# Even-layer attention: values of all pairs projected once, ahead of the first pair, with tokens as rows; head 1's probabilities divided on ScalarE

## The edit

The value projections leave the pairs. Eight new units `("values", c)` hold, for chunk c of the features, all 1024 value columns (one row of 4 KB per partition). Ahead of pair 0 PE multiplies them with the tokens as the stationary side, so that the result has tokens as rows: four banks (two token halves x two column halves) of 512 columns, 96 matmuls of 512 columns in place of 192 of 256. ACT copies them into `XH`, which is free then, and `mix` reads its pair's columns there. vT, vN, the value transposes and their copies are gone, a pair has four projections, and a step's order changes on PE, ACT and DVE. PE's eight steps and the cross steps are written out, no longer looped; ACT's and DVE's loop stays. In each even step the division of head 1's probabilities moves from DVE to ACT (`second_probs`); head 0's stays.

```diff
         for n in range(8):
             add(("mem", n), (n + 4) % SLOTS)
+        for c in range(DC):
+            add(("values", c), (c + 2) % SLOTS)
         for g in range(PAIRS):
-            for m in range(NBR + 2):
+            for m in range(NBR + 1):
                 add(("pair", 0, g, m), m)
...
+                for c in range(DC):
+                    load(0, 0, [U.at[("values", c)]], w_in[0][:, c:c + 1, (NBR + 1) * D:(NBR + 2) * D])
...
-                if m == 0 and norm is None:
-                    pe.wait_ge(S["third_read"], PAIRS if pair.cross else pair.g)
+                if pair.cross:
+                    pe.wait_ge(S["third_read"], PAIRS)
+                elif m == 1 and pair.g > 0:
+                    pe.wait_ge(S["third_read"], pair.g)
...
+            def values_unit(c):
+
+                w = split(0, 0, [U.at[("values", c)]], 1)
+                pe.wait_ge(s_nlo, DC * NORM_MIX0 + c + 1)
                 for t in range(TT):
+                    if c == 0:
+                        pe.wait_ge(s_me, 2 * t + 2)
+                    for hf in range(2):
+                        last = mm3(value_bank(t, hf), part(HS, A_, c, tok(t)), part(w, A_, 0, slice(hf * 512, (hf + 1) * 512)),
+                                   c == 0, c == DC - 1, skip_group_check=True)
...
                     if not now.cross:
                         project(nxt, 0)
-                        turn_values(now)
                         project(aft, 0)
...
-                p(0)
-                turn_values(now)
-                p(1)
+                p(0, 1, 2)
                 turn_probs(now, 0)
-                p(2, 3)
+                p(3)
                 turn_probs(now, 1)
                 scores(nxt)
-                p(4)
                 mix(now)
...
+                for c in range(DC):
+                    values_unit(c)
                 for m in range(first.mats):
-                    project(first, m, norm if m == 0 else None)
-                pe.wait_ge(s_me, 2 * 2)
+                    if m < 2:
+                        pe.wait_ge(s_vout, m + 1)
+                    project(first, m)
+                pe.wait_ge(s_vout, 2 * TT)
                 scores(first)
-                steps(pe, step)
+                for g in range(NPAIR):
+                    step(pair_at(0, g), *(pair_at(0, h) if h < NPAIR else None for h in (g + 1, g + 2)))
...
+            def second_probs(pair):
+
+                S = s_at[0]
+                act.wait_ge(S["summed"], 2 * pair.g + 2)
+                act.wait_ge(S["dve_rden"], 2 * pair.g + 2)
+                for t, (a, b) in enumerate(((0, P), (P, CAUSAL))):
+                    last = A(probs(pair, 1)[:, a:b], tmp[:, a:b], ACT.Copy, scale=rden[:, 1, t:t + 1])
+                last.then_inc(S["probs"], 1)
...
                     e(0)
-                    values()
                     h(0)
+                    exps(now, 1)
                     e(1)
-                    exps(now, 1)
                     h(1)
+                    e(2)
                     probsT(now, 0)
-                    e(2)
+                    second_probs(now)
                     h(2)
                     e(3)
                     probsT(now, 1)
                     h(3)
-                    e(4)
                     h(4)
```

More of the change, by code:

```diff
@@ L250, in __init__ @@
         self.kind = "cross" if self.cross else ("even", "odd")[l]
-        self.mats = 1 if self.cross else self.nbr + 2
+        self.mats = 1 if self.cross else (NBR + 1, 3)[l]
         self.gs = gs
@@ L448, in build @@
         s_hi, s_lo, s_used = map(sem, ("unit_hi", "unit_lo", "unit_used"))
-        names = ("evacuated", "turned_v", "values", "scores", "scores_read", "masked", "max", "exp",
+        names = ("evacuated", "scores", "scores_read", "masked", "max", "exp",
                  "added", "summed", "third_left", "third_read", "probs", "probs_turned", "probsT", "mixed", "mix_hi", "mix_lo", "dve_rden")
@@ L507, in score_columns, with value_bank @@
             return src.rearrange("p (b s) -> p b s", b=b1 - b0)
-        def value_bank(pair):
-            return ps[:, 5 if pair.l == 0 else 2, 0:SEQ]
+        def value_bank(t, hf):
+            return ps[:, ((3, 4), (2, 7))[t][hf], :]
         def one_bank(pair):
@@ L759, in _ @@
             mask_pair(0, 0, True)
-            u = U.at[("pair", 0, 1, NBR + 1)]
+            u = U.at[("pair", 0, 1, NBR)]
             mask_pair(1, 1, True)
@@ L863, in product, with project @@
                 last.then_inc(s_used, 1)
-            def project(pair, m, norm=None):
+            def project(pair, m):
                 S = s_at[pair.l]
@@ L957, in mix @@
                 elif pair.l == 0:
-                    pe.wait_ge(S["values"], pair.g + 1)
-                    v = vN[:, :, :]
+                    v = XH[:, :, pair.g * P:(pair.g + 1) * P]
                 else:
@@ L1000, in p @@
                             project(nxt, m)
-                if isinstance(now.g, int) and now.g >= LATE:
+                if now.g >= LATE:
                     ahead = {LATE: ((), (0,)), LATE + 1: ((1, 2), (3,)), LATE + 2: ((4, 5), (6,))}[now.g]
@@ L1113, in _ @@
                     norm_turn(NORM_MIX0, range(4 * (n - 3), 4 * (n - 3) + 4))
[L1114 to L1115 removed]
+            stream()
             norm_turn(NORM_FFN0)
@@ L1419, in evac @@
                     act.wait_ge(S["mixed"], 2 * pair.g - 1)
-                if not pair.cross and m == pair.nbr + 1 and not (isinstance(pair.g, int) and pair.g < 1):
-                    act.wait_ge(S["turned_v"], pair.g)
-                dst = qT[:, pair.par, m, :] if m < pair.nbr else kT[:, pair.par, :] if m == pair.nbr else vT[:, :]
+                dst = qT[:, pair.par, m, :] if m < pair.nbr else kT[:, pair.par, :]
                 nc.scalar.copy(dst, ps[:, pair.bank(m), 0:SEQ]).then_inc(S["evacuated"], 1)
@@ L1473, in e @@
                         evac((nxt, aft)[m], 0)
[L1474 to L1477, removed]
                 exps(now, 0)
@@ L1544, in step_odd, with values_out, stream @@
                     mix_hi(g)
-            def stream(done):
+            def values_out(t, hf):
+                if (t, hf) != (1, 1):
+                    act.wait_ge(s_vmade, 2 * t + hf + 1)
+                else:
+                    act.wait_ge(s_used, U.at[("values", DC - 1)] + 1)
+                nc.scalar.copy(XH[:, t, hf * 512:(hf + 1) * 512], value_bank(t, hf)).then_inc(s_vout, 1)
+            def stream():
                 act.sem_inc(s_at[0]["probsT"], 1)
                 a, b = pair_at(0, 0), pair_at(0, 1)
-                for m in range(done, a.mats):
+                for c in range(2, DC):
+                    hi(0, 0, [U.at[("values", c)]])
+                for m in range(3):
                     hi_mat(a, m)
+                for t in range(TT):
+                    for hf in range(2):
+                        values_out(t, hf)
+                hi_mat(a, 3)
                 for m in range(a.mats):
@@ L1580, in _ @@
                 hi(0, 0, [U.at[("mem", n)]])
-            for m in range(3):
-                hi_mat(pair_at(0, 0), m)
+            for c in range(2):
+                hi(0, 0, [U.at[("values", c)]])
             mem_out(1)
             act.wait_ge(s_scrw, 16)
-            stream(3)
+            stream()
             def half_copy(i, first, ns):
@@ L1941, in head_probs @@
                     dve.wait_ge(S["probs_turned"], n + 1)
+                if pair.kind == "even" and hh:
+                    return
                 for t, (a, b) in enumerate(((0, n0), (n0, n0 + SEQ))):
@@ L1955, in step @@
                     low(0)
-                    if isinstance(now.g, int) and now.g == LATE:
-                        head_probs(now, 1)
-                        low(1)
-                    else:
-                        low(1)
-                        head_probs(now, 1)
+                    head_probs(now, 1)
+                    low(1)
                     low(2)
-                    low(3)
                 else:
@@ L1982, in stream @@
                 dve.sem_inc(s_at[0]["mix_lo"], 1)
-                for m in range(pair_at(0, 0).mats):
+                for c in range(DC):
+                    lo(0, 0, [U.at[("values", c)]])
+                for m in range(NBR + 1):
                     lo_mat(pair_at(0, 0), m)
-                for m in range(pair_at(0, 1).mats):
+                for m in range(NBR):
                     lo_mat(pair_at(0, 1), m)
                 head_scores(pair_at(0, 0))
+                lo_mat(pair_at(0, 1), NBR)
                 steps(dve, step)
```

22 lines of the change are left out of this document (9 added, 13 removed).

## What the kernel has to compute

```python
h = rmsnorm(x, mixer_norm[i])
parts = split_cols(h @ even_w_in[j], [ATTN_W] * N_DIL + [ATTN_W, ATTN_W, CROSS_WIDTH])
mix = mixer_dilated(parts[:N_DIL], parts[N_DIL], parts[N_DIL + 1], rel_bias)
qc = parts[N_DIL + 2]
cross = cross_attention(qc, mem_n, w_mem_kv[i])
x = x + jnp.concatenate([mix, cross], axis=-1) @ w_out[i]
```

## Where the time went without the edit

| | before |
|---|---|
| median of 3 runs | 1534.47 us (1531.19 to 1534.48) |
| the profiled execution | 1534.58 us, its span 1532.8 us |
| PE busy | 1513.6 us, 99% |
| DVE busy | 1316.3 us, 86% |
| ACT busy | 1124.7 us, 73% |
| POOL busy | 95.3 us, 6% |
| first layer's attention | about 38 to 231 us |

### One profiled run, no edit

How to read it: one execution, slowest core, us unless ns; L and a number is a source line. 1 busy time by engine, 2 the same in 40 slices (tenths; PEclk the granted TensorE clock), 3 DMA queues, 4 the chain that set the end, 5 groups by cost and what they waited for, 6 DMA issues and landing times.

```text
span 1532.8 us, 25011 instructions
## 1 busy us (share of the span) xinstructions
PE 1513.6 (99%) x8132; PEld 1280.9 (84%) x8132; DVE 1316.3 (86%) x1783; ACT 1124.7 (73%) x1487; POOL 95.3 (6%) x70
## 2 busy tenths in 40 slices
PE   9999999999999999999999999999999999999997
PEld 8999978888898788888888888888888888888886
DVE  5788868777778879998998998998998998998997
ACT  6565566544557668788788888788788888878875
POOL 2422100000030000000000000000000000000000
PEclk9999999999999989999999999999999999999999
DMA  9944546666633579999999999999999999999992
GB/s 283 241 138 137 152 129 190 190 186 192 170 90 90 164 291 369 391 380 390 381 369 389 378 374 385 380 377 376 382 396 360 384 395 358 387 391 352 401 385 112
DMA packets 225973, 455.39 MB, mean 297 GB/s; under 512 B 12848, under 2 KB 119488, under 8 KB 225920
## 3 DMA queue, kind: packets, MB, share of 16 engines
q1 hardware_dynamic: 221712, 439.52, 79.5%
q0 software_dynamic: 4208, 15.22, 3.9%
HBM read 445.52 MB, written 9.18 MB: 297 GB/s over the span
## 4 chain that ended last, share of the span: by engine, by line
PE 93%; DVE 4%; ACT 1%; issue 1%; DMA 0%; SPq 0%; ACTq 0%; DVEq 0%
PE ps L815 26%; PE ps L817 26%; PE ps L816 26%; PE ps L1139 5%; PE ps L1141 3%; PE ps L1327 2%; PE ps L931 2%; PE ps L967 1%; PE ps L947 1%; DVE w_lo L1824 1%; PE ps L1269 0%; DMA big<-in_w_mem_kv 0%; DVE X L2030 0%; DVE small L1920 0%; DVE pr L2190 0%
## 5 line engine op out<-in xcount | busy, mean ns | idle before, releaser
L1824 DVE TENSOR_TENSOR w_lo<-big,w_hi 128x1024 fp32r<-128x1024 f32 (+1 forms) x830 | 977.6, 1217 | 121.4 <-ACT w_hi L1711 52.2
L1711 ACT CAST w_hi<-big 128x1024 fp32r<-128x1024 f32 x672 | 693.5, 1056 | 139.1 <-PE ps L817 135.5
L815 PE MATMUL ps<-w_hi,m_hi 128*128 128x512 f32 (+1 forms) x1008 | 392.6, 389 | 1.5 <-DVE w_lo L1824 1.3
L817 PE MATMUL ps<-w_hi,m_lo 128*128 128x512 f32 (+1 forms) x1008 | 389.7, 387 | 0.0
L816 PE MATMUL ps<-w_lo,m_hi 128*128 128x512 f32 (+1 forms) x1008 | 389.6, 386 | 0.0
L815 PEld LDWEIGHTS ps<-w_hi,m_hi 128*128 128x128 f32 x1008 | 189.5, 188 | 41.5 <-issue 4.3
L817 PEld LDWEIGHTS ps<-w_hi,m_lo 128*128 128x128 f32 x1008 | 189.5, 188 | 38.2
L816 PEld LDWEIGHTS ps<-w_lo,m_hi 128*128 128x128 f32 x1008 | 189.6, 188 | 36.9
L1364 ACT CAST w_hi<-big 128x1024 fp32r<-128x1024 f32 (+2 forms) x166 | 164.8, 1003 | 39.5 <-PE ps L817 32.4
L815 PE MATMUL ps<-w_hi,h_two 128*128 128x512 f32 (+1 forms) x464 | 182.1, 392 | 0.0
L817 PE MATMUL ps<-w_hi,h_two 128*128 128x512 f32 (+1 forms) x464 | 179.5, 387 | 0.0
(11 more groups left out here) (309 smaller groups left out, 1560.6 us busy)
## 6 DMA issues: line engine op xcount, KB each, us to landing
big<-in_odd_w_gate SPq DMA_DIRECT2D x112, 1024.0 KB, 7.3
big<-in_odd_w_up SPq DMA_DIRECT2D x112, 1024.0 KB, 7.7
big<-in_odd_w_down SPq DMA_DIRECT2D x112, 1024.0 KB, 7.6
big<-in_even_w_in SPq DMA_DIRECT2D x42, 512.0 KB, 4.3
big<-in_even_w_gate SPq DMA_DIRECT2D x22, 512.0 KB, 4.6
big<-in_even_w_up SPq DMA_DIRECT2D x22, 512.0 KB, 3.9
big<-in_even_w_down SPq DMA_DIRECT2D x22, 512.0 KB, 4.7
big<-in_w_out SPq DMA_DIRECT2D x20, 512.0 KB, 3.7
```

What stands on the lines that cost most here:

```text
L815: mm(dst, a[0], b[0], start=start, stop=False, **kw)
L817: return mm(dst, a[1], b[0], start=False, stop=stop, **kw)
L1711: nc.scalar.copy(w_hi[:, slot, :], ring[s][:, (u % 2) * UNIT:(u % 2 + 1) * UNIT]).then_inc(s_hi, 1)
L1824: return V.tensor_tensor(dst, src, lead.bitcast(F32), ALU.subtract)
```

## Expected

PE-bound (93% of the chain). First scores 71.99, first step 15.77, six steps of 16.11 to 184.42, last step 17.06: cross scores 201.48 against 199.04, about 2.5 us later; from 1534.47 that gives 1537.0 us, range 1532.0 to 1541.0.

## Measured

New time over old: 1.0035, so close to no change.

Over seven runs each, the changed kernel took 1538.14 us in the median (1537.62 to 1540.41) and the kernel before 1532.77 (1531.19 to 1534.48): a ratio of 1.0035, 95% interval 1.0025 to 1.0046, 5.4 us slower. The forecast of 1537.0 and its range hold that time. Its likeliest case, 2.5 us slower and within 0.3%, does not hold the change: it is 5.4 us, and 0.35% in the middle of an interval that reaches from 0.25 to 0.46%, so most likely just over that bound. That the forecast time lies only 1.1 us under the measured one is in part luck: it was built on a median of three runs of the kernel before, 1534.47, and over seven runs that kernel took 1.7 us less.

What follows compares the result with a forecast made beforehand.

Steps and rivals of the forecast that it cites:

- likeliest case: Whole kernel: forecast as worked out, about 2.5 us slower and within 0.3%, chance 0.58.
- PE's work and paces: PE in a step: 0.12 us per 256-column matmul, 0.228 per 512; own step 15.70, from 18.80 less 2.88 and 0.22.
- the 3.24 for scores, mix and change-overs: Term of PE's step: 182.48 to 191.36 plus 0.12, less two projections, read from the kernel before.
- The 0.62 from the second transposes to the scores: End of each step on PE: second transposes 0.33 plus key wait 0.29.
- The start: Layer's beginning: PE starts at 37.96, values take 21.89, four projections 11.52, key's copy 0.62; first scores at 71.99.
- that rival: Start: first values' load comes late, PE starts 1.5 late, 2.2 with copies behind it, 1539.2 us; chance 0.06.
- The path around PE: DVE-ACT chain from scores to query's copy: 12.61 against PE's 12.20, so PE waits 0.41 and a step is 16.11.
- The division hides on ScalarE: Head 1's division on ACT in each step: 0.68 us, hidden behind projection 3, fitting by 0.02.
- ScalarE becomes the bound: Rival, copy of projection 1 to key's copy: each 0.1 us beyond 0.70 costs 0.7; chance 0.18 with other step causes.
- The last step: Pair 7 to cross scores: 13.74 to first output unit, 2.84, 0.48, together 17.06 against 16.56; PE waits over 3 us.
- The 2.84 for the output unit: Last step: output projection unit on PE, 12 x 0.228 = 2.73 plus 0.11 where it follows transposes.
- what follows the attention: Behind the cross scores: same order, chain stays on PE, so the shift of about 2.5 us goes through.

Runs made afterwards that it cites:

- e11: e10 with the second head's division back on VectorE; 1530.19 us, ratio 0.9980 to the kernel before.
- e1: Changed kernel with ScalarE's copy of projection 1 (the query's) moved ahead of head 1's exponentials; 1535.21 us, ratio 1.0018 to the kernel before.
- e7: e6 plus, in every step, VectorE's first split of the next weights moved behind the first head's division; 1532.97 us, ratio 0.9998 to the kernel before.
- e5: Kernel before with only the second head's two divisions moved to ScalarE, behind the third projection's copy; 1539.59 us, ratio 1.0039.
- e3: Changed kernel with fourteen unused 512-column matmuls filling PE's long wait in the last step; 1538.25 us, ratio 1.0034 to the kernel before.
- e9: Same kernel as e3, run and profiled again; 1537.02 us, ratio 1.0036 to the kernel before.
- e2: Changed kernel with VectorE's two splits for output columns 3 and 4 moved behind head 0's division in the last step; 1536.62 us, ratio 1.0019 to the kernel before.
- e10: e7 with, in the last step, the second head's weighting on VectorE ahead of three splits instead of behind; 1528.77 us, ratio 0.9980 to the kernel before.
- e6: Changed kernel with the edits of e1 and e2 together; 1534.62 us, ratio 1.0008 to the kernel before.
- e4: Changed kernel with head 1's division back on VectorE, values ahead kept; 1539.29 us, ratio 1.0043 to the kernel before.

## Review

### Why the prediction missed its likeliest case

Every number is the changed kernel's trace against the prediction's own steps.

- *PE's work and paces: right within 0.16 a step.* The values run at 0.228, the steps have 15.54 us of PE's own work (e11) against 15.70 worked out. What was too long is the 3.24 for scores, mix and change-overs: the projection between scores and mix took 3.06 there (165.85 to 168.91), of which only 2.88 was taken off, and the change-over of 0.18 went with it. The 0.62 from the second transposes to the scores, part of it an estimated wait of 0.29, is 0.63 in e11 (181.86 to 182.49), where no wait is listed. These are rows of PE's timeline in the kernel before:

```profile
165.85 0.39 PE L815 MATMUL ps<-h_two,w_hi 128*128 128x256 f32 x1
...
168.91 0.43 PE L967 MATMUL ps<-pts,vN 128*64 128x256 f32 x1
```

- *The start: right, 0.28 better.* First scores at 71.71 against 71.99. The first values begin at 37.67, not at 37.96, and were not late, so that rival is out.
- *The path around PE is the bound in a step: right in mechanism, short by 0.21.* 16.33 against 16.11 (and 16.03 against 15.77 in the first), 1.5 us in all. Scores to VectorE's read took 2.31 or 2.38 instead of 2.26 (87.74 to 90.05, 169.32 to 171.70), from the sum to the exponentials 0.06 passed that had no term (180.09 to 180.15), and the projection behind the wait took 2.98 to the transposes (182.09 to 185.07), 0.10 over the 2.88, the change-over that the prediction gave only to an output unit behind transposes. The copy to PE took 0.40, as worked out (181.69 to 182.09). e1 and e7 show the chain as it was drawn: take the exponentials or one split out of it, and steps shrink by 0.36 and then 0.33, to within 0.1 of PE's work.
- *The division hides on ScalarE: right here, 0.70 against 0.68.* Two ACTIVATEs of 128 and 256 columns stand 0.70 in the queue (183.53 to 184.23). The Trainium skill, "ScalarE: Activation LUTs", what ACT_TABLE_LOAD costs, gives an ACTIVATE a fixed part, a part for each pointer operand, 0.833 ns an element and an overlap of consecutive ones, by which the two come to 0.69 (an estimate from its figures, with one pointer operand each and the overlap taken off each); the trace agrees. The rival "ScalarE becomes the bound" did not occur in this kernel, and e5 shows what it would have cost: 6 us, by the order of the queue rather than by its length.
- *The last step: this is the step that failed.* It had 13.74 us to the first output unit, then 2.84, then 0.48. Measured are 13.91, then 4.91 (199.60 to 204.51), then 0.42. "PE waits over 3 us here" stood there and was right at 3.30; what such a wait does to the clock was not priced. The 2.84 for the output unit is the mis-sized term: of the 2.07 that it lacks, 2.0 us is the granted clock of 0.50, as e3 and e9 show by filling the wait.

The sum of the misses, -0.28 + 0.26 + 1.29 + 2.18, is 3.45, which is 204.93 less 201.48. And what follows the attention kept the shift, as forecast: 5.9 at the addition to X in the first layer, and 5.9 at 554.2 and 560.1 us.

The forecast took the order on VectorE and ScalarE as given, rightly for this kernel. With four moves in that order (e1, e2, e7, e10) the changed kernel becomes 4.0 us faster than the kernel before.

### What to carry to other kernels

- When work is taken out of the bound engine's loop, the cover of every chain beside it goes too. Write down the chain from one set of scores to the next; it is the new step if it is the longer one, and an instruction in it that nobody needs yet (a split, exponentials ahead of a copy) costs time until the next longest chain is met: here 1.5 us of exponentials and 1.1 us of split, moved away, gave 0.36 and 0.33 a step.
- A wait of PE of 2 or 3 us can have two prices, the wait and the lower clock behind it. Price both, and judge such an edit by landmarks in the trace as well as by medians, since the clock varies from run to run elsewhere.
- On an in-order queue an instruction costs its wait as well as its length: 0.7 us of division with a wait of 1.33 ahead of it, on an engine that had stood idle for 1.56 there, made the copy behind it 0.8 us later in each step.

### What the runs showed of the hardware

- The granted clock fell to 0.50 behind single waits of 3.30 us (the changed kernel), and it also fell behind one of 2.04 that followed another of 1.03 (e7: 0.62 over the four us behind it; e6 alike); it stayed at 1.00 with waits of 1.03, 0.84 and 0.96 (e2), and where matmuls into an unused bank filled the wait. With 512 columns the pace was 0.43 at the one level and 0.228 at the other.
- At the start and at 555 to 575 us the clock fell in some executions and not in others of kernels that are alike there. In the stretch from 555 to 575 us it fell in eight of the thirteen profiles. First scores came at 71.5 to 71.9 us in seven profiles and at 72.15 in e4, with a granted clock of 1.00 from 11 to 14 us; in e3, e10 and e11 they came at 73.20, 72.92 and 74.51, with a granted clock of 0.50, 0.51 and 0.93 from 11 to 14 us, and of 0.50 in e11 from 14 to 17. Such shifts, of 1 to 3 us, are as large as the spread of one kernel's runs. The Trainium skill, "TensorE: Matmul & The Clock Gate", what's actually happening, says that how many matmuls run at the lower clock at the start varies from run to run with the same kernel; the starts here agree (e3 and e9 are one kernel, with 0.50 and 1.00 from 11 to 14 us).
- VectorE's split of 1.13 to 1.23 us took 1.57 to 1.66 where it ran beside GpSimd's making of the masks (e1 at 150.66, beside the masks at 149.88; e10 at 166.04, beside those at 165.25), at no cost, since it was over ahead of the scores' end. In e5 one took 2.18 (169.48) and held the scores' reads up. In the kernel before, such splits kept 1.22 and 1.26 (162.90, 165.09), and there the masks of a pair took 5.58 us (163.17) instead of 4.72 (168.14 in the changed kernel).
